# Relative-position tables: made at the border between the first macaron block and the mixer, spread in DRAM beside the gate units

**Profiler page.** One profiled execution on the slowest core, in us unless ns is written; L12 is line 12 of the kernel. 1 busy time (PEld: TensorE's weight loads), 2 busy tenths in 40 slices (PEclk: granted clock), 3 DMA queues, 4 the chain that ended last, 5 costly groups with the idle time before them and its releaser, 6 DMA issues.

```text
span 3547.6 us, 45219 instructions
## 1 busy us (share of the span) xinstructions
PE 3415.3 (96%) x18490; PEld 2867.5 (81%) x18490; DVE 2016.3 (57%) x2034; ACT 1537.9 (43%) x1563; POOL 331.4 (9%) x379
## 2 busy tenths in 40 slices
PE   6999889999999999999999899999999999999998
PEld 4875678888888888888888699898888788888886
DVE  2655567775566654444444678895455544444445
ACT  3323356653455443333333555663443443333333
POOL 1000000000000000000000147661000000000000
PEclk8999999999999999999999999999899999999999
DMA  9999667776666557976556655667235555555553
GB/s 342 360 335 346 184 193 225 225 226 217 189 188 192 189 186 184 207 204 190 190 190 191 178 154 154 169 174 238 87 102 192 166 190 190 190 191 193 189 189 139
DMA packets 528551, 713.18 MB, mean 201 GB/s; under 512 B 12935, under 2 KB 345023, under 8 KB 522880
## 3 DMA queue, kind: packets, MB, share of 16 engines
q1 hardware_dynamic: 507584, 643.87, 57.5%
q0 software_dynamic: 16016, 62.66, 6.9%
q10 hardware_dynamic: 4784, 4.27, 0.4%
HBM read 698.94 MB, written 11.80 MB: 200 GB/s over the span
## 4 chain that ended last, share of the span: by engine, by line
PE 81%; DVE 8%; ACT 4%; issue 3%; DMA 2%; POOL 1%; ACTq 0%; SPq 0%; DVEq 0%; POOLq 0%
PE ps L2761 9%; PE ps L2763 9%; PE ps L2762 9%; PE ps L2631 8%; PE ps L2632 8%; PE ps L2635 8%; PE ps L2563 7%; PE ps L2564 3%; DVE w_lo L1503 3%; ACT w_hi L910 2%; PE ps L2582 2%; PE ps L2583 1%; PE ps L2584 1%; DMA stage<-in_w_ada 1%; PE ps L2595 1%
## 5 line engine op out<-in xcount | busy, mean ns | idle before, releaser
L1503 DVE TENSOR_TENSOR w_lo<-stage,w_hi 128x2048 fp32r<-128x2048 f32 x480 | 1111.6, 2316 | 1103.2 <-ACT w_hi L910 1091.5
L910 ACT ACTIVATE w_hi<-stage 128x2048 fp32r<-128x2048 f32 x476 | 911.4, 1915 | 1319.2 <-PE ps L2763 575.9
L2761 PE MATMUL ps<-w_hi,xt 128*128 128x512 f32 x1408 | 552.5, 392 | 3.4 <-DVE xt L1565 1.8
L2763 PE MATMUL ps<-w_hi,xt 128*128 128x512 f32 x1408 | 549.8, 390 | 0.0
L2762 PE MATMUL ps<-w_lo,xt 128*128 128x512 f32 x1408 | 549.6, 390 | 0.0
L2563 PE MATMUL ps<-xt,w_hi 128*128 128x512 f32 x1320 | 471.5, 399 | 6.5 <-DVE w_lo L1503 6.5
L2631 PE MATMUL ps<-w_hi,hid_hi 128*128 128x512 f32 x1152 | 449.6, 390 | 5.9 <-DVE w_lo L1503 5.9
L2632 PE MATMUL ps<-w_lo,hid_hi 128*128 128x512 f32 x1152 | 448.2, 389 | 0.0
L2564 PE MATMUL ps<-xt,w_lo 128*128 128x256 f32 x1320 | 371.1, 281 | 0.0
L2635 PE MATMUL ps<-w_hi,hid_lo 128*128 128x512 f32 x1152 | 354.7, 389 | 0.0
L2761 PEld LDWEIGHTS ps<-w_hi,xt 128*128 128x128 f32 x1408 | 265.5, 189 | 58.9 <-issue 2.3
(11 more groups left out here) (444 smaller groups left out, 4575.1 us busy)
## 6 DMA issues: line engine op xcount, KB each, us to landing
stage<-in_w_in SPq DMA_DIRECT2D x88, 1024.0 KB, 5.7
stage<-in_w_up SPq DMA_DIRECT2D x88, 1024.0 KB, 5.8
stage<-in_ffn_w_gate SPq DMA_DIRECT2D x88, 1024.0 KB, 5.2
stage<-in_ffn_w_up SPq DMA_DIRECT2D x88, 1024.0 KB, 5.2
stage<-in_ffn_w_down SPq DMA_DIRECT2D x88, 1024.0 KB, 5.5
stage<-in_w_ada SPq DMA_DIRECT2D x64, 1024.0 KB, 7.8
stage<-in_w_down SPq DMA_DIRECT2D x44, 1024.0 KB, 5.7
stage<-in_w_out SPq DMA_DIRECT2D x32, 1024.0 KB, 5.6
```

Of the source, the lines that this page charges most:

```text
L910: act.activation(w_hi[:, u % 2 * UNIT:(u % 2 + 1) * UNIT], slot(u % SLOTS), ACT.Copy).then_inc(hi_made, 1)
L1503: dve.tensor_tensor(w_lo[:, part], slot(u % SLOTS), w_hi[:, part].bitcast(F32), ALU.subtract).then_inc(split_made, 1)
L2761: pe.matmul(dst, chunk(xt_hi, k, m), wh, start=k == 0, stop=False)
L2763: last = pe.matmul(dst, chunk(xt_lo, k, m), wh, start=False, stop=k == KC - 1)
```

**Old kernel.**

- time, median of 3 runs: 3548.76 us (3547.35 to 3549.83)
- profiled execution, its own time: 3549.4 us
- its span: 3547.6 us
- mean granted TensorE clock: 0.974
- TensorE busy (PE): 3415.3 us, 96%
- VectorE busy (DVE): 2016.3 us, 57%
- ScalarE busy (ACT): 1537.9 us, 43%
- chain that ended last: PE 81%, DVE 8%, ACT 4%, issue 3%, DMA 2%, POOL 1%

**Task.**

```python
def second_block(x, ...):
    f1 = _swiglu(_rmsnorm(h, ffn1_pre_g), ffn1_w_gate, ffn1_w_up, ffn1_w_down)
    h = h + 0.5 * _rmsnorm(f1, ffn1_post_g)              # first macaron block
    u = _rmsnorm(h, mix_pre_g)
    proj = u @ w_in                                      # ..., g_a, g_b: the gate units
    ...
    o_nsa = _nsa(q, kc, vc, ksl, vsl, kw, vw, g_nsa, ..., rel_bias)
    mixed = (sigmoid(g_a) * y_a + sigmoid(g_b) * (o_nsa @ nsa_w_o)) @ w_out
    ...
def _nsa(...):
    def dense_bias(dist):                                # dist = t - position
        bias = rel_bias[_rel_bucket(dist)]               # 32 buckets x 16 heads
    s_c = einsum(q, k_cmp) * scale + dense_bias(dist_c)  # compressed keys
    s_s = einsum(q, kg) * scale + bias_s                 # selected keys
    s_w = einsum(q, kw) * scale + dense_bias(dist_w)     # window
```

**Patch.** The tables are made behind down11, into banks 6 and 7 instead of 2 and 3. ScalarE copies them out behind the root of the mixer's norm. The one-hot matrices and the tables lie at other places of SBUF and are loaded during up11. GpSimd's queue writes each table to DRAM once; the 128-fold copies of the 16 rows are made from DRAM to DRAM on the queue of the weight loads, one behind every second gate unit. GpSimd's write of x to DRAM now comes ahead of the tables'.

```diff
@@ -243,10 +243,10 @@
     cmp_s = sb("cmp_s", 2 * 240, at=RB)
     cmp_t = sb("cmp_t", 2 * 512, at=RB + 2048, parts=15)
     biasc = sb("biasc", 2 * 240, at=RB + 6144)
-    oh_rev = sb("oh_rev", 384, at=FN, parts=33)
-    oh_fwd = sb("oh_fwd", 512, at=FN + 1536, parts=33)
-    rev_sb = sb("rev_sb", 384, at=FN + 3584, parts=16)
-    bias_sb = sb("bias_sb", 480, at=FN + 5120)
+    oh_rev = sb("oh_rev", 384, at=OV + 20480, parts=33)
+    oh_fwd = sb("oh_fwd", 512, at=OV + 22016, parts=33)
+    rev_sb = sb("rev_sb", 384, at=OV + 45056, parts=16)
+    bias_sb = sb("bias_sb", 480, at=OV + 46592)
     relb = sb("relb", 16, parts=33)
     pos2 = sb("pos2", P, at=SEL + 1536, parts=32)
     pos_t = sb("pos_t", 32)
@@ -276,6 +276,7 @@
 
     ps = ctx.enter_context(nc.psum_tensor("ps", [P, 8 * 512], F32))
     gates_dram = nc.dram_tensor("gates_scratch", [2, D], F32).ap()
+    rev_rows = nc.dram_tensor("rev_rows", [16, 384], F32).ap()
     rev_dram = nc.dram_tensor("rev_scratch", [16, P, 384], F32).ap()
     bias_dram = nc.dram_tensor("bias_scratch", [P, 480], F32).ap()
     x_dram = nc.dram_tensor("x_scratch", [P, MT * D], F32).ap()
@@ -300,7 +301,7 @@
         bcast_made score_made arg_made exp_made pt_made num_made num_taken h_ssq h_done
         ym_turned ym_copied ym_hi row_in row_used to_dram side_in
         pair_e1 pair_d1 pair_e2 pair_d2 pair_e3 hid_made conv_step x_made out_done
-        swapped vn_copied oh_in rev_made rev_copied rev_out strips_in biasc_made
+        swapped vn_copied oh_in rev_made rev_copied rev_out rev_spread strips_in biasc_made
         quarter diag_made hid_turned small_in pos_made pos_copied raw_made hn_gelu ht_made ht_copied kv_made
         kv_copied cs_made cs_max cs_exp cs_done ct_made ct_copied co_made co_copied sc_made sc_max sc_exp
         pt_turned pt_copied av_made av_taken o_added on_turned pair_sum on_hi on_lo
@@ -493,7 +494,17 @@
         load("vr", 4, 1, value_rows(I["w_in_2"]))
         load("in2", 4, 5, tiles(I["w_in_2"]))
         load("in2", 4, 1, last_tiles(I["w_in_2"]), 20)
-        load("gg", 4, 8, tiles(I["w_in_2"], GA_IN2))
+        gate_tiles = tiles(I["w_in_2"], GA_IN2)
+        sp.wait_ge(S["rev_out"], 32)
+        with sp.Fori(0, 8) as i:
+            for u in range(4):
+                (dst, src), = gate_tiles(i, u)
+                sp.wait_ge(split_made, plan["gg"][1] + (i * 4 + u - SLOTS + 1))
+                sp.dma_start(dst, src).then_inc(landed[u], 16)
+                if u % 2:
+                    h = i * 2 + u // 2
+                    sp.dma_start(rev_dram[ds(h, 1)],
+                                 rev_rows[ds(h, 1), :].unsqueeze(1).to_broadcast([1, P, 384])).then_inc(S["rev_spread"], 16)
 
         def column_pair(w, i):
 
@@ -640,19 +651,16 @@
         for k in range(2):
             pool.dma_start(pos2[:, k * DH:(k + 1) * DH], I["cmp_pos_2"]).then_inc(S["small_in"], 16)
 
-        pool.wait_ge(S["x_made"], 3)
+        pool.wait_ge(split_used, plan["up11"][1] + 2)
         pool.dma_start(oh_rev[:, :], I["k_oh_rev"]).then_inc(S["oh_in"], 16)
         pool.dma_start(oh_fwd[:, :], I["k_oh_fwd"]).then_inc(S["oh_in"], 16)
         pool.dma_start(relb[0:32, :], I["rel_bias_2"]).then_inc(S["oh_in"], 16)
         pool.dma_start(live[:, :], I["k_live"]).then_inc(S["oh_in"], 16)
+        pool.wait_ge(S["x_made"], 4)
+        pool.dma_start(x_dram, x_nat[:, :]).then_inc(S["to_dram"], 16)
         pool.wait_ge(S["rev_copied"], 1)
         pool.dma_start(bias_dram, bias_sb[:, :]).then_inc(S["rev_out"], 16)
-        for h in range(NH):
-            pool.wait_ge(split_used, plan["up10"][1] + 22 + 2 * h)
-            pool.dma_start(rev_dram[h:h + 1], rev_sb[h:h + 1, :].unsqueeze(1).to_broadcast([1, P, 384])).then_inc(S["rev_out"], 16)
-
-        pool.wait_ge(S["x_made"], 4)
-        pool.dma_start(x_dram, x_nat[:, :]).then_inc(S["to_dram"], 16)
+        pool.dma_start(rev_rows, rev_sb[:, :]).then_inc(S["rev_out"], 16)
         for v, n in enumerate(("ssm_b_re_2", "ssm_b_im_2")):
             pool.dma_start(bc[:, v * 512:(v + 1) * 512].rearrange("p (j c) -> p j c", c=16),
                            I[n].rearrange("(j g) p c -> (g p) j c", g=2)).then_inc(S["s5_in"], 16)
@@ -707,6 +715,7 @@
                 load_c(1)
 
         pool.wait_ge(S["y_made"], 16)
+        pool.wait_ge(S["rev_out"], 32)
         pool.dma_start(biasc[:, :], bias_dram).then_inc(S["small_in"], 16)
 
         def return_gates(to, first, count, at):
@@ -720,6 +729,7 @@
         return_gates(sg_a, 0, 4, 0)
         pool.wait_ge(split_used, plan["mix"][1] + 4)
         pool.wait_ge(S["cw_made"], 8)
+        pool.wait_ge(S["rev_spread"], 16 * NH)
         pool.dma_start(strips[:, :].rearrange("p (h x) -> p h x", h=NH),
                        bass.AP(rev_dram.tensor, 127, [[383, P], [P * 384, NH], [1, T]])).then_inc(S["strips_in"], 16)
         pool.wait_ge(S["glu_a"], 1)
@@ -1347,6 +1357,10 @@
                 split_values(1)
                 square_new(5)
                 root(5)
+                act.wait_ge(S["rev_made"], 1)
+                act.activation(rev_sb[:, :], bank(6, 0, 384, 16), ACT.Copy)
+                act.wait_ge(S["biasc_made"], 1)
+                act.activation(bias_sb[:, :], bank(7, 0, 480), ACT.Copy).then_inc(S["rev_copied"], 1)
                 for g in range(8):
                     scaled_hi(3, g, C_MP)
             elif 1 < t < 4:
@@ -1747,13 +1761,6 @@
                     if part:
                         after(u)
 
-        def take_bias():
-
-            dve.wait_ge(S["rev_made"], 1)
-            dve.tensor_copy(rev_sb[:, :], bank(2, 0, 384, 16))
-            dve.wait_ge(S["biasc_made"], 1)
-            dve.tensor_copy(bias_sb[:, :], bank(3, 0, 480)).then_inc(S["rev_copied"], 1)
-
         def ffn_rows(n, enter, after, beside):
 
             for part, (f0, chunks) in enumerate(PARTS):
@@ -1762,8 +1769,6 @@
                 def take(half):
 
                     half_done(dve, f"down{n}0", half)
-                    if n == 1:
-                        dve.wait_ge(S["rev_out"], 16 * (NH + 1))
                     for m in range(MT):
                         last = dve.tensor_copy(f_nat[:, m * D + half * HALF:m * D + (half + 1) * HALF], rows_cols(half, m))
                     last.then_inc(S["rows_taken"], 1)
@@ -2168,8 +2173,6 @@
                 link.then(dve.tensor_scalar(x_nat[:, m * D:(m + 1) * D], f_nat[:, m * D:(m + 1) * D],
                                             stats[:, 24 + m:25 + m], None, ALU.mult))
                 dve.sem_inc(S["x_made"], 1)
-            elif v == 12:
-                take_bias()
 
         def after_post(e, n_rows, name):
 
@@ -2238,6 +2241,8 @@
             dve.wait_ge(S["cc_made"], c + 1)
             if c:
                 dve.wait_ge(S["y_made"], 2 * c)
+            else:
+                dve.wait_ge(S["rev_out"], 32)
             cr, ci = bank(5, 0, P), bank(5, P, P)
             f = [pc(14 + v)[:, 4 * c:4 * c + 4].unsqueeze(2).to_broadcast([P, 4, 32]) for v in range(2)]
             b3 = lambda a: a.rearrange("p (j n) -> p j n", n=32)
@@ -2659,6 +2664,8 @@
             for g in groups:
                 if n == 1 and g >= 2:
                     pe.wait_ge(S["norm_hi"], 8 * n + g - 1)
+                if n == 3 and g == 2:
+                    pe.wait_ge(S["rev_copied"], 1)
                 if n > 2 and g >= 4:
                     pe.wait_ge(S["norm_done"], 8 * n + g - 3)
                 src = f_nat if n in (0, 2) else x_nat
@@ -2703,11 +2710,12 @@
         def bias_rows():
 
             pe.wait_ge(S["oh_in"], 64)
-            pe.matmul(bank(2, 0, 384, 16), relb[:, :], oh_rev[:, :], start=True, stop=True).then_inc(S["rev_made"], 1)
+            pe.wait_ge(S["rows_taken"], 2 * rows_index["down11"] + 1)
+            pe.matmul(bank(6, 0, 384, 16), relb[:, :], oh_rev[:, :], start=True, stop=True).then_inc(S["rev_made"], 1)
             for m in range(MT):
                 for i in range(NCMP):
                     a = 255 + P * m - 16 * i - 31
-                    last = pe.matmul(bank(3, m * 240 + i * 16, 16), oh_fwd[:, a:a + P], relb[:, :],
+                    last = pe.matmul(bank(7, m * 240 + i * 16, 16), oh_fwd[:, a:a + P], relb[:, :],
                                      start=True, stop=True)
             last.then_inc(S["biasc_made"], 1)
 
@@ -2788,15 +2796,11 @@
                                    else 2 * rows_index[f"down{n}0"] + j + 1)
                     elif u == 0:
                         pe.wait_ge(S["hid_made"], hid0 + 4 * (j - 1))
-                        if n == 1 and part == 0 and j == 2:
-                            pe.wait_ge(S["rev_copied"], 1)
                     unit(v)
                     if part == 0 and j == 0:
                         between(u)
                     if j and u == 1:
                         turn_hid(j - 1)
-                    if n == 1 and part == 0 and v == 11:
-                        bias_rows()
                 before = plan[down][1]
                 for half in range(2):
```

(1 more changed line is left out.)

**Effect.** New time over old: 0.9961, so close to no change.

| | before | after |
|---|---|---|
| time, median | 3548.76 us (3546.52 to 3553.51, 7 runs) | 3534.99 us (3532.86 to 3537.51, 7 runs) |
| profiled execution: own time, span | 3549.4, 3547.6 us | 3537.51, 3535.7 us |
| mean granted clock | 0.974 | 0.980 |
| TensorE busy | 3415.3 us | 3414.5 us |

The change makes the kernel faster by 13.8 us, a ratio of 0.9961 with the interval 0.9952 to 0.9970. TensorE does the same work, and it waits less.

What follows compares the result with a forecast made beforehand. TensorE was taken as the limit, never idle in the first macaron block but standing still at the border to the mixer. 3548.8 - 13.9 for the tables + 1 for new stalls = 3536 us, range 3530 to 3544.

Steps and rivals of the forecast that it cites:

- The price in the block: First macaron block, TensorE never idle: removing the table matmuls saves 11.8 us plus 2.1 us of slow clock, 13.9 us.
- The border costs nothing: Border to the mixer: tables end near 2006 us, 4 us ahead of diag; ScalarE's copies fit its idle time; 0 to 1 us.
- What a spread weighs: Each 192 KB spread takes 3.3 us of DMA time; in the gate units the DMA share rises from 0.63 to 0.89.
- One microsecond of new stalls in the gate units: Gate units: with spreads on the weights' queue, loads running units ahead, 1 us of new stalls is counted.
- The rival of the forecast: Gate units: each spread holds the weights' queue 8.9 us, 104 us lost less 14, 3639 us; slower was given 0.05.

**Why the prediction was right, and where a step of it was not.**

**Main cause.** TensorE's 62 table matmul records (31 products of a 33-row table, two records each) take 11.9 us. Before, they stood in a stretch where TensorE never waits, so the kernel paid for them in full. They also brought the granted clock down to half behind them, which cost another 2.25 us of full-size matmuls. At the border TensorE waited 16.07 us for VectorE's diag, and the tables fit in there: the wait is now 2.69 us. With the tables' matmuls left out, and the copies and the spreads still in the block, TensorE's clock stayed at full there and its later instructions were ahead by 14.2 us. (Its median time was 18.4 us lower; 3.4 us more came from shorter half-clock stretches in the attention stage, 1,100 us later, whose cause stays open.) The change gave 14.2 us in the block and 13.8 us in the median time.

**The price in the block: right.** The forecast counted 11.8 us for the matmuls and 2.1 us for the slow clock behind them, 13.9 us. Measured were 11.94 and 2.25 us.

**The border costs nothing: right, with less room than thought.** The forecast left 4 us between the end of the tables and diag, and there were 2.7 us, because diag itself came earlier. That the room is limited showed when the thirty compressed-key products were made twice: they added 13.2 us, TensorE's wait for diag was gone, and its later work came 10.4 us later, where 13.2 less the 2.7 us of wait is 10.5. The median time rose by about 7 us, with an uncertainty of some 5. ScalarE's copies took 1.0 us in a gap that it had, and delayed nothing.

**What a spread weighs: wrong, without harm.** The forecast read 3.3 us of DMA time for each 192 KB spread from the block, 0.3 of share every 11 us, and expected the gate units' share to rise from 0.63 to 0.89. It rose to 0.66 there. Over 260 us of gate units the share was 0.68 with the spreads and 0.65 with them moved elsewhere, an estimated 0.03 x 260 / 16 = 0.5 us each. The block's reading was true for the block: with the spreads moved alone, its share fell from 0.93 to 0.60, an estimated 3.6 us for each. What did not carry over is the form of the transfer. In the block the source is one row in SBUF, issued by GpSimd, 8.9 us from issue to landing; in the gate units it is a row in DRAM, issued by SyncE, 5.5 us. The queue is not what makes it lighter: with all sixteen rows copied from DRAM by one transfer on GpSimd's queue, the same 3.15 MB took 9.6 us of the 16 engines, 0.6 us a row, against 68.5 us, 4.3 us a row, from SBUF on that queue. That leaves the source as the likely cause; that it was one transfer instead of sixteen, at another place, was not told apart from it. The rival of the forecast, a queue held for 8.9 us by each spread and 104 us lost, never came near.

**One microsecond of new stalls in the gate units: the size came out, the reason was wrong.** TensorE loses 1.45 us at one place there. The forecast put it down to the spreads on the weights' queue. With all sixteen spreads in the gate units and the tables left in the block, there was no such step. With the tables at the border and the spreads out of the gate units, it was there. It goes with the moment at which two engines meet: where VectorE's TENSOR_SCALAR started 0.06 us ahead of GpSimd's operation it took 0.42 us, and where GpSimd was 0.17 us ahead it took 1.40 us. In all seven traces the order and the step went together; that the order alone makes the step was not forced by an edit. The Trainium skill, page "SBUF — State Buffer", section "Who interferes with whom", says that VectorE in its two-port modes and GpSimd share one pair of ports as an exclusive lock, that tensor_scalar is among the operations that can take it, and that the order of issue decides who waits. By that rule, the traces agree: 0.42 or 1.40 us by who came first. What moved the two engines by a fifth of a microsecond against each other stays open; issuing GpSimd's loads ahead of its wait did not undo it.

**Not in the forecast: diag is earlier.** The border's wait and the tables together are shorter by 1.48 us. Before, GpSimd was issuing its loads of the state-space part while VectorE made diag, in 1.36 us; after, GpSimd stood waiting for the tables' copies, and the pair took 0.48 us. A smaller step of VectorE ahead of it, beside such a load as well, fell from 0.76 to 0.17 us. Together that is 1.47 us. With those loads put ahead of that wait again, the pair took 1.17 us and TensorE's turning began 0.7 us later; the smaller step stayed at 0.17 us. 0.81 us of this gain went back at once: the half-clock stretch lasts 17.1 us in both traces, and the turning, starting earlier in it, ran 5.1 us at half clock instead of 3.4.

**How near the sum came is partly luck.** The 3536 us of the forecast stand beside 3534.99 measured. The price in the block was right by its mechanism. The 1 us for the gate units stood for a cause that the runs refute, and the 0.67 us that were left of the earlier diag were not in the sum.

**The traffic of the block as the source of the gain** was the strongest rival once the result was known, and is excluded: with the spreads moved alone the kernel took 3549.03 us beside 3550.26 us, a ratio of 0.9995 (0.9985 to 1.0005).

**What to carry to other kernels.**

Independent work belongs where the engine that executes it stands waiting, and the gain is its whole price in the old place, including the slow clock that it leaves behind. Before moving it, take the length of the new place's wait, the work's length at the clock that it will have there, and what else ends the wait: beyond the wait that is left, more work costs its full time. A transfer's weight read at one place holds only for the same kind of transfer: the same bytes took seven times less of the engines' time from DRAM than from one row of SBUF each.

**What the runs showed of the hardware.**

- The granted clock fell while TensorE was at work and not waiting. In before it went to half 2.8 us into the tables, with no idle time before them in the block, and the spacing of the small matmul records went from 0.112 to 0.213 us. It stayed there for 13.7 us, 4.6 us of them under full-size matmuls behind the tables. With the tables' matmuls left out, the granted clock in this place was 1.00.
- The same 60 records took 11.2 us where they began at full clock and 13.0 us where all of them ran at half.
- Two engines that meet within 0.2 us can swap places between two kernels that are alike in that stretch, and one step of VectorE then takes 1.40 instead of 0.42 us.
- Sixteen copies of 192 KB raised the DMA share by 0.33 over 176 us from SBUF on GpSimd's queue, and by 0.03 over 260 us from DRAM on SyncE's. From DRAM on GpSimd's queue, in one transfer, the same bytes took 9.6 us of the 16 engines' time, where from SBUF they took 68.5.
